# Up projections of a ten-stage transformer program: one pass of 512 columns for the high weights instead of two of 256

## The edit

In the feed-forwards alone, the high and low parts of the activations lie side by side (`h_both`), and one product of the high weights with both, 512 columns wide, takes the place of two of 256 columns. Its first half collects high x high, to which the product of the low weights is added; its second half collects high x low. So each half of an up tile (gate, value) needs a whole bank: even tiles use banks 0 and 1, odd tiles 2 and 7 (`up_bank`); there are two sets of banks in rotation where there were three. Bank 7 held the row of roots, which now goes to bank 3 in the feed-forwards. ScalarE copies the second half of each bank to `corr`, VectorE adds it to the first half, and multiplies the sum by the row of roots. The semaphores `corr_ready` and `up_sum` are new.

```diff
--- before.py
+++ after.py
@@ -164,8 +164,8 @@
         w_hi = sb("w_hi", [P, RING, CH], F32R)
         w_lo = sb("w_lo", [P, RING, CH], F32R)
         x = sb("x", [P, 2, D])
-        h_hi = sb("h_hi", [P, 16, S], F32R)
-        h_lo = sb("h_lo", [P, 16, S], F32R)
+        h_both = sb("h_both", [P, 16, 2, S], F32R)
+        h_hi, h_lo = h_both[:, :, 0, :], h_both[:, :, 1, :]
         par = sb("par", [P, NP_])
         cst = sb("cst", [P, NC_])
         hn = sb("hn", [P, 2, S])
@@ -198,7 +198,7 @@
         gain_loaded = sem("gain_loaded")
         piece_sq, v_ready, turned = sem("piece_sq"), sem("v_ready"), sem("turned")
         root_diag, row_sum, row_done = sem("root_diag"), sem("row_sum"), sem("row_done")
-        up_ready = sem("up_ready")
+        up_ready, corr_ready, up_sum = sem("up_ready"), sem("corr_ready"), sem("up_sum")
         evac_v = sem("evac_v")
         sq_done, sum_done, stat_read = sem("sq_done"), sem("sum_done"), sem("stat_read")
         ars_done, newton = sem("ars_done"), sem("newton")
@@ -247,6 +247,10 @@
         def sum_at(q):
 
             return ss[:, 2 * (q % 2) + q // 2:2 * (q % 2) + q // 2 + 1]
+
+        def up_bank(a, m):
+
+            return bank[((0, 1), (2, 7))[a][m]]
 
         def turn_bank(n):
 
@@ -284,6 +288,7 @@
         t_n = region(A0 + 6144, NH * 6 * GW)
         lin = region(0, 2, 512)
         up_n = region(1536, 2, 512)
+        corr = region(2560, 2, 512)
         u32 = region(1024, 2, S)
         xs = region(2560, 2, D)
         UP = S + 2 * PADC
@@ -482,7 +487,7 @@
                         act.wait_ge(x_loaded, 16)
                     nc.scalar.activation(xs_piece(q), x_piece(q), ACT.Square, accum_out=sum_at(q)).then_inc(piece_sq, 1)
 
-            def prenorm(c0, gain):
+            def prenorm(c0, gain, row_bank=stat):
 
                 if c0:
                     split_hi(c0 + 1, second=True)
@@ -504,7 +509,7 @@
                 split_hi(c0 + 2)
                 k["row"] += 1
                 act.wait_ge(row_sum, k["row"])
-                nc.scalar.activation(rs_row[:, :], stat[:, 0:S], ACT.Copy).then_inc(row_done, 1)
+                nc.scalar.activation(rs_row[:, :], row_bank[:, 0:S], ACT.Copy).then_inc(row_done, 1)
 
             def post(c):
 
@@ -551,8 +556,14 @@
                 T0 = k["ffn"] * FT
                 pb = PA["ffn_dw"] + index * FT * 8
 
-                def centre(t, a):
-
+                def centre(t, a, used):
+
+                    act.wait_ge(chunk_used, used)
+                    if not isinstance(t, int) or t >= 2:
+                        act.wait_ge(up_ready, t + (T0 - 1))
+                    for m in range(2):
+                        nc.scalar.activation(corr[:, a, m * S:(m + 1) * S], up_bank(a, m)[:, S:2 * S], ACT.Copy)\
+                                 .then_inc(corr_ready, 1)
                     act.wait_ge(up_ready, t + (T0 + 1))
                     if not isinstance(t, int) or t >= 2:
                         act.wait_ge(prod_done, t + (T0 - 1))
@@ -574,15 +585,15 @@
                     nc.scalar.activation(w_hi[:, c % RING, :], raw[:, c % RING, :], ACT.Copy).then_inc(hi_done, 1)
 
 
-                centre(0, 0)
-                centre(1, 1)
+                centre(0, 0, c0 + 1)
+                centre(1, 1, c0 + 2)
                 split_hi(c0 + 3)
                 gelu(0, 0)
                 gelu(1, 1)
                 with act.Fori(1, FT // 2) as i:
                     loop_split(i, 0)
                     for a in range(2):
-                        centre(i * 2 + a, a)
+                        centre(i * 2 + a, a, i * 3 + (c0 + a))
                         loop_split(i, 1 + a)
                         gelu(i * 2 + a, a)
                 split_hi(c0 + 34)
@@ -591,7 +602,7 @@
 
             for name in stages:
                 c0 = first_chunk[name]
-                prenorm(c0, lambda t: pcol(*pre_gain(name, t)))
+                prenorm(c0, lambda t: pcol(*pre_gain(name, t)), bank[DOWN0] if name.startswith("ffn") else stat)
                 if name == "mix":
                     for c in range(9):
                         if c:
@@ -944,12 +955,16 @@
                 T0 = k["ffn"] * FT
                 pb = PA["ffn_dw"] + index * FT * 8
 
-                def up_norm(t, a, bank_, used):
-
-                    dve.wait_ge(chunk_used, used)
+                def up_norm(t, a):
+
+                    dve.wait_ge(corr_ready, t * 2 + (2 * T0 + 2))
                     if not isinstance(t, int) or t >= 2:
                         dve.wait_ge(taps_done, t * 4 + (4 * T0 - 4))
-                    nc.vector.tensor_tensor(halves(up_n[:, a, :]), halves(bank[bank_][:, :]),
+                    for m in range(2):
+                        nc.vector.tensor_tensor(up_n[:, a, m * S:(m + 1) * S], up_bank(a, m)[:, 0:S],
+                                                corr[:, a, m * S:(m + 1) * S], ALU.add).then_inc(up_sum, 1)
+                    dve.wait_ge(up_sum, t * 2 + (2 * T0 + 2))
+                    nc.vector.tensor_tensor(halves(up_n[:, a, :]), halves(up_n[:, a, :]),
                                             rs_row[:, :].unsqueeze(1).broadcast_to([P, 2, S]), ALU.mult).then_inc(up_ready, 1)
 
                 def taps(t, a):
@@ -990,8 +1005,8 @@
                                             ALU.subtract).then_inc(lo_done, 1)
 
                 prenorm(gain, c0)
-                up_norm(0, 0, c0 % 3, c0 + 1)
-                up_norm(1, 1, (c0 + 1) % 3, c0 + 2)
+                up_norm(0, 0)
+                up_norm(1, 1)
                 taps(0, 0)
                 taps(1, 1)
                 split_lo(c0 + 3)
@@ -1003,11 +1018,11 @@
                     if not isinstance(i, int):
                         loop_split(i, -1)
                     loop_split(i, 0)
-                    up_norm(i * 2, 0, (c0 + 2) % 3, i * 3 + c0)
+                    up_norm(i * 2, 0)
                     gated_value(i * 2 + (-1), 1)
                     parts(i * 2 + (-1), 1, used)
                     taps(i * 2, 0)
-                    up_norm(i * 2 + 1, 1, (c0 + 3) % 3, i * 3 + (c0 + 1))
+                    up_norm(i * 2 + 1, 1)
                     loop_split(i, 1)
                     gated_value(i * 2, 0)
                     taps(i * 2 + 1, 1)
@@ -1293,13 +1308,13 @@
                             last = nc.tensor.transpose(turn_bank(n)[:, at:at + P], x[:, j, t * P:(t + 1) * P], ident)
                     last.then_inc(turned, 1)
 
-            def root_row():
+            def root_row(row_bank=stat):
 
                 k["row"] += 1
                 pe.wait_ge(root_diag, 2 * k["row"])
                 if k["stat"]:
                     pe.wait_ge(stat_read, k["stat"])
-                nc.tensor.matmul(stat[:, 0:S], ones, hn[:, 0, :], start=True, stop=True).then_inc(row_sum, 1)
+                nc.tensor.matmul(row_bank[:, 0:S], ones, hn[:, 0, :], start=True, stop=True).then_inc(row_sum, 1)
 
             def product(dst, w_parts, x_parts, start, stop, **kw):
 
@@ -1446,17 +1461,24 @@
             def ffn(c0):
                 T0 = k["ffn"] * FT
 
-                def up(t, c, slot_c, between=None):
+                def up(t, a, c, slot_c, wait_h=None, between=None):
 
                     pe.wait_ge(lo_done, c + 1)
-                    if not isinstance(t, int) or t >= 3:
+                    if not isinstance(t, int) or t >= 2:
                         pe.wait_ge(up_ready, t + (T0 - 1))
-                    for m in range(2):
-                        for kt in range(8):
-                            last = product(bank[slot_c % 3][:, m * S:(m + 1) * S], weights(slot_c, (8 * m + kt) * P),
-                                           h_parts(kt), kt == 0, kt == 7)
-                            if between and (m, kt) == (1, 2):
-                                between()
+                    steps = [(m, kt) for m in range(2) for kt in range(8)]
+                    if wait_h is not None:
+                        steps = [(m, kt) for kt in range(8) for m in range(2)]
+                    for m, kt in steps:
+                        if wait_h is not None and m == 0:
+                            pe.wait_ge(hlo_done, wait_h + kt + 1)
+                        hi, lo = weights(slot_c, (8 * m + kt) * P)
+                        both = h_both[:, kt, :, :].rearrange("p a b -> p (a b)")
+                        nc.tensor.matmul(up_bank(a, m)[:, :], hi, both, start=kt == 0, stop=False, skip_group_check=True)
+                        last = nc.tensor.matmul(up_bank(a, m)[:, 0:S], lo, h_hi[:, kt, :], start=False, stop=kt == 7,
+                                                skip_group_check=True)
+                        if between and (m, kt) == (1, 2):
+                            between()
                     last.then_inc(chunk_used, 1)
 
                 def down(i, c, slot_c, first=False, last_=False):
@@ -1464,14 +1486,16 @@
                     down_chunk(c, slot_c, 8, first, last_, [(ulo_done, i * 2 + (T0 + 1 + a)) for a in range(2)])
 
 
```

(12 more changed lines are left out.)

## The computation

```python
D_MODEL, SEQ, D_FF = 1024, 256, 2816

def rmsnorm(x, g):
    xf = x.astype(jnp.float32)
    y = xf * lax.rsqrt(jnp.mean(xf * xf, axis=-1, keepdims=True) + EPS)
    return y.astype(x.dtype) * g

def conv_ffn(h, w_up, dw_w, dw_b, w_down):   # w_up 1024 x 5632, w_down 2816 x 1024
    u = dwconv(h @ w_up, dw_w, dw_b)          # depthwise, 3 taps along the tokens
    val, gate = jnp.split(u, 2, axis=-1)
    return (jax.nn.gelu(gate) * val) @ w_down

# in each layer
h = rmsnorm(x, norm2_g[i])
x = x + conv_ffn(h, ffn_w_up[i], ffn_dw_w[i], ffn_dw_b[i], ffn_w_down[i])
```

## The kernel as it stood

| | us |
|---|---|
| median of 3 runs (lowest to highest) | 1828.08 (1827.92 to 1829.35) |
| the profiled execution's own time | 1826.84 |
| its span | 1825.0 |
| TensorE (PE) busy in the span | 1724.8 (95%) |
| TensorE's weight loads (PEld) | 1572.4 (86%) |
| VectorE (DVE) busy | 1375.0 (75%) |
| ScalarE (ACT) busy | 888.3 (49%) |

### One profiled run, no edit

One profiled execution on the slowest core, in us unless ns is written; L12 is line 12 of the kernel. 1 busy time (PEld: TensorE's weight loads), 2 busy tenths in 40 slices (PEclk: granted clock), 3 DMA queues, 4 the chain that ended last, 5 costly groups with the idle time before them and its releaser, 6 DMA issues.

```text
span 1825.0 us, 30932 instructions
## 1 busy us (share of the span) xinstructions
PE 1724.8 (95%) x11454; PEld 1572.4 (86%) x11454; DVE 1375.0 (75%) x2174; ACT 888.3 (49%) x1195; POOL 225.4 (12%) x226
## 2 busy tenths in 40 slices
PE   7997899989799999999999999999999999799998
PEld 7855899979689998976999989997899989679997
DVE  5765887869868877766777884457787779968877
ACT  4464554452165445546654463434555452166453
POOL 0000892000000000000000023000595000000000
PEclk9998999999899999989999999999999999999999
DMA  6223355433145544531455545422454543125443
GB/s 264 96 101 127 129 189 200 178 122 115 47 185 185 204 165 165 180 116 47 151 190 189 187 159 196 176 113 74 160 187 186 200 161 114 48 100 201 168 185 130
DMA packets 40142, 277.88 MB, mean 152 GB/s; under 512 B 4480, under 2 KB 4608, under 8 KB 7808
## 3 DMA queue, kind: packets, MB, share of 16 engines
q1 hardware_dynamic: 38560, 270.51, 40.2%
q0 software_dynamic: 1504, 6.29, 1.0%
HBM read 275.74 MB, written 1.05 MB: 152 GB/s over the span
## 4 chain that ended last, share of the span: by engine, by line
PE 78%; DVE 17%; ACT 3%; issue 2%; DMA 1%; SPq 0%; ACTq 0%; DVEq 0%
PE bank L1306 14%; PE bank L1307 14%; PE bank L1308 14%; PE bank L1388 7%; PE bank L1389 7%; PE bank L1390 7%; DVE arena L1131 6%; DVE w_lo L763 4%; PE bank L1429 2%; PE bank L1410 2%; PE bank L1361 2%; PE bank L1346 2%; PE bank L1348 1%; PE bank L1347 1%; PE bank L1293 1%
## 5 line engine op out<-in xcount | busy, mean ns | idle before, releaser
L1306 PE MATMUL bank<-h_hi,w_hi 128*128 128x256 f32 x2552 | 730.3, 286 | 12.3 <-DVE w_lo L763 11.6
L1307 PE MATMUL bank<-h_hi,w_lo 128*128 128x256 f32 x2552 | 723.2, 283 | 0.0
L1308 PE MATMUL bank<-h_lo,w_hi 128*128 128x256 f32 x2552 | 723.1, 283 | 0.0
L1306 PEld LDWEIGHTS bank<-h_hi,w_hi 128*128 128x128 f32 x2552 | 490.8, 192 | 19.5 <-DVE w_lo L763 8.2
L1307 PEld LDWEIGHTS bank<-h_hi,w_lo 128*128 128x128 f32 x2552 | 490.8, 192 | 3.6 <-issue 1.4
L1308 PEld LDWEIGHTS bank<-h_lo,w_hi 128*128 128x128 f32 x2552 | 490.7, 192 | 0.0
L763 DVE TENSOR_TENSOR w_lo<-raw,w_hi 128x2048 fp32r<-128x2048 f32 (+2 forms) x116 | 250.1, 2162 | 111.0 <-ACT w_hi L423 110.7
L989 DVE TENSOR_TENSOR w_lo<-raw,w_hi 128x2048 fp32r<-128x2048 f32 x145 | 328.9, 2294 | 1.1 <-ACT w_hi L574 1.0
L562 ACT ACTIVATE arena<-arena,par 128x256 f32<-128x256 f32 x220 | 120.4, 595 | 358.9 <-DVE arena L952 358.9
L574 ACT ACTIVATE w_hi<-raw 128x2048 fp32r<-128x2048 f32 x150 | 286.1, 1907 | 18.4 <-PE bank L1390 18.2
L1388 PE MATMUL bank<-w_hi,h_hi 128*128 128x512 f32 x632 | 251.1, 397 | 27.0 <-DVE w_lo L763 11.8
(11 more groups left out here) (136 smaller groups left out, 1563.8 us busy)
## 6 DMA issues: line engine op xcount, KB each, us to landing
raw<-wstream SPq DMA_DIRECT2D x251, 1024.0 KB, 4.8
arena<-window_bias POOLq DMA_DIRECT2D x4, 768.0 KB, 6.8
arena<-dilated_bias POOLq DMA_DIRECT2D x8, 256.0 KB, 3.2
raw<-wstream SPq DMA_DIRECT2D x4, 384.0 KB, 3.4
raw<-wstream SPq DMA_DIRECT2D x6, 256.0 KB, 3.1
x<-x_in SPq DMA_DIRECT2D x1, 1024.0 KB, 5.2
cst<-consts SPq DMA_DIRECT2D x1, 1024.0 KB, 12.5
sq<-gains POOLq DMA_DIRECT2D x2, 512.0 KB, 3.7
```

The costliest lines, as they stand in the source:

```text
L1306: nc.tensor.matmul(dst, w_parts[0], x_parts[0], start=start, stop=False, **kw)
L1307: nc.tensor.matmul(dst, w_parts[1], x_parts[0], start=False, stop=False, **kw)
L1308: return nc.tensor.matmul(dst, w_parts[0], x_parts[1], start=False, stop=stop, **kw)
```

## A guess before measuring

TensorE limits the loop before; VectorE's added work then takes nearly all the gain. Each feed-forward loses 3.9 + 1.6 - 2 = 3.5 us, five times about 18 us, giving 1846 us, range 1826 to 1872.

## On the chip

The edit cost 1.1% of the run time.

The changed kernel takes 1847.6 us (median of 4 runs, 1842.1 to 1851.9) against 1828.7 us for the kernel before; the ratio is 1.0107 (95% interval 1.0080 to 1.0134). It is slower by 18.9 us, about 1%. The profiled execution, the fastest of the four, took 1842.1 us; its span is 1839.9 us, 14.9 us more than that of the kernel before.

The account below looks back on a forecast made before the run.

Parts of the forecast that it names:

- The edges: Beginning and end of each feed-forward: sums, copies and adds in series cost about 3.9 us, later last taps some 1.6 us.
- The loop's gain: Feed-forward loop: some 0.2 us an iteration left after VectorE's added work, 2 us a feed-forward.
- the pair of products: TensorE in the loop: one product of 512 and one of 256 take 0.346 us, replacing three of 256 at 0.36 us.
- VectorE's cycle: Feed-forward loop: VectorE's iteration rises from 13.9 to 16.7 us, perhaps 17.2, against TensorE's 16.5.
- the wait until the odd tile is copied: VectorE in the loop: waits for ScalarE's even-tile GELU and two half copies, about 1.0 us an iteration.
- the adds: VectorE in the loop: four adds of 256 columns, with a wait on its own sums, about 1.8 us an iteration.
- The sum: Each feed-forward: beginning plus end minus loop gain, net 3.5 us slower, five times about 18 us.
- The strongest way to the other side: VectorE stays under 16.5 us, late start caught up in loop: 25 us gained, about 10 lost, 1815 us; faster 0.15.

## Looking back

### Why the prediction was right, and where its reason was not

The main cause of the 18.9 us: joining the two sums (ScalarE's copies, VectorE's adds) holds up the beginning and the end of each of the five feed-forwards, where TensorE waits for VectorE. With copies and adds left out and the same products in the same banks, the kernel took 1816.4 us, 12 us faster than the kernel before; the joining costs 31.2 us on top.

- **The edges, forecast at 3.9 us at the beginning and 1.6 us at the end of a feed-forward, were the right place, and their sum was about the right size.** In the third feed-forward the way from the first product to the fifth up tile grew from 29.64 to 34.12 us (+4.48), and the wait before the last down chunk from 1.01 to 1.82 us (+0.81). The sum, 5.3 us, is close to the 5.5 us forecast, with more at the beginning and less at the end. The mechanism at the beginning was the one forecast: the row of roots, copy, sum and tap of two tiles, then the splits, in series over ScalarE and VectorE. But it ends one tile later than forecast. The prediction took the split that releases the fourth tile as its end; there TensorE was 2.89 us late, not 3.9 us, and by the fifth tile another 1.59 us. When that split was moved ahead of the two sums, TensorE's wait there vanished, and the fifth tile still came 34.12 us after the first product (1843.1 us in all). What counts is all of VectorE's work, and its waits for ScalarE's copies, from the row of roots to the fifth tile's split. The prediction gives 3.9 and 1.6 us without their working; that their sum fits is in part luck.
- **The loop's gain, forecast at 0.2 us an iteration, was 0.19 us, for another reason.** The prediction had TensorE come down from 16.9 to 16.5 us and VectorE, at 16.7 us, take most of it back. In fact TensorE stays the limit: its iteration is 16.79 us, it never waits in the loop, and VectorE and ScalarE wait for it (2.79 us an iteration on ScalarE). The mis-sized term is the pair of products: 0.353 us was measured where 0.346 us was forecast from neighbours of equal width, so half of the gain was never there. VectorE's cycle was overrated: while it was behind it grew from 13.91 to 16.30 us, by 2.4 us where 2.8 had been forecast: 0.82 us for the wait until the odd tile is copied (forecast 1.0) and about 1.6 us for the adds (forecast 1.8). With the products of one width grouped, TensorE's iteration fell to 16.61 us and VectorE still kept up. From the fifth tile (905.78 and 914.78 us) to the last two down chunks (1053.13 and 1060.48 us) the loop gained 147.35 - 145.70 = 1.65 us; 2 us had been forecast.
- **The sum.** 4.48 + 0.81 - 1.65 = 3.64 us in the third feed-forward, against 3.5 us forecast; the five together, each from its first to its last product, lost 17.5 us in the profiled execution. The whole spans differ by 14.9 us, since the stages between took 2.6 us less, and the medians by 18.9 us; the slower executions of the changed kernel, up to 1851.9 us, left no trace that shows where they lost more. The number came out well partly because errors made up for each other: TensorE's rate and VectorE's cycle in the loop, the beginning and the end at the edges.
- **The strongest way to the other side, 1815 us with VectorE keeping up and the late start caught up in the loop, was half met.** VectorE did keep up, but TensorE gained some 8 us in the loops and not 25 us, and it was busy there without a pause (85 of 85 us, before and after). So it has no idle time with which to catch up: what it loses at the beginning is lost.
- **The clock, which the prediction left out, did not decide.** After its wait of 2.67 us in the third feed-forward TensorE ran with a granted clock of 0.69 and then 0.83 (part of the time at 1.2 GHz, part at 2.4 GHz). In the fifth, after 2.56 us, the clock stayed at 1.00, and TensorE then waited 1.55 us for VectorE at the fifth tile. Both took 34.1 us to the fifth tile: VectorE's chain set it either way. Where TensorE came last at a lowered clock, in the fourth, it began the fifth tile 0.24 us after VectorE's split was done. The Trainium skill, "TensorE: Matmul & The Clock Gate", section "What's actually happening", says that the slow clock is the default and that activity releases it; this trace agrees so far as the fall to 0.69 came in the stretch right after a wait. But of two waits of 2.56 us, the one in the second feed-forward was followed by a fall (0.64) and the one in the fifth was not.

The Trainium skill, "TensorE: Matmul & The Clock Gate", section "Back-to-back issue gap", gives N/2.4 + 2.5 ns for an isolated product of N columns at the fast clock, 216 and 109 ns here; by it three products of 256 would take 328 ns and the pair 325 ns, a gain of 0.08 us an iteration, an estimate from that page. The same section gives about 131 ns for a product of 512 columns in a sustained stream. The traces show 236 ns for the 512 in the pair, 227 ns in the down chunks and 117 to 120 ns for 256 columns, which is nearer to the first figure, 8 to 20 ns above it; the 131 ns are not met by any of them.

What is not settled: why a product of 512 columns costs 236 ns between two of 256 and 227 ns among its like. Only the order was varied, which brought the pair from 0.353 to 0.348 us. A split of the fourth chunk that really lies in VectorE's idle time, ahead of its wait for the row of roots, was not tried.

### What to carry to other kernels

Work moved from the engine that is the limit in the loop to engines with room there is free only in the loop: where each stage begins and ends with a chain over those engines, it is paid in full, once a stage, and a busy limiting engine cannot win it back. So write down for each stage how far the other engines are ahead at its first tiles and at its last (0.87 us here at the fifth, with the joining left out), and count added latency against that slack, all of it once. And when a product takes the place of two narrower ones, take its price from the distance of starts in the mix that will run, not from a stretch where all are alike: half of the expected gain lay in 7 ns a pair.

### What the runs showed of the hardware

- Products of different width in turn cost more than each among its like: 236 + 117 = 353 ns in turn, 348 ns a pair with eight of each width in a row.
- The length of TensorE's wait did not tell whether the clock would fall. After waits of 2.56 us at the same place in two feed-forwards the granted clock was 0.64 in one and 1.00 in the other; after waits before the last down chunk it stayed at 1.00 all five times in the changed kernel (1.77 to 1.82 us), and fell four times in five with grouped products (1.86 us). What decides it is open.
- Where VectorE's chain was the limit anyway the halved clock cost nothing (34.12 us with it, 34.11 us without). In the last two down chunks, in the run with grouped products, it cost 1.6 us (14.8 against 13.2 us), as much as the loop had gained.
